# Layer 1's attention begins inside its last in-projection block, and two of layer 2's prefetched units move behind layer 1's last expert matrix

**Profile.** How to read it: one execution, slowest core, us unless ns; L and a number is a source line. 1 busy time by engine, 2 the same in 40 slices (tenths; PEclk the granted TensorE clock), 3 DMA queues, 4 the chain that set the end, 5 groups by cost and what they waited for, 6 DMA issues and landing times.

```text
span 954.7 us, 11823 instructions
## 1 busy us (share of the span) xinstructions
PE 915.4 (96%) x4596; PEld 559.7 (59%) x4596; DVE 398.2 (42%) x836; ACT 309.2 (32%) x631; POOL 159.0 (17%) x220
## 2 busy tenths in 40 slices
PE   3999999999999999999899999999999999999997
PEld 2878766787443444443478777776886344444443
DVE  4666467525121223223748554464434122222123
ACT  4545458714110111112435445464332111111110
POOL 2524323310000000000321344441010000000000
PEclk9999989999999999999999999999899999999999
DMA  9844642279799999999434463454867999999994
GB/s 309 264 132 138 214 135 79 71 275 397 299 422 423 420 423 422 417 410 420 144 97 132 160 186 101 140 138 157 331 264 322 402 423 421 423 421 422 421 422 178
DMA packets 56779, 271.56 MB, mean 284 GB/s; under 512 B 5840, under 2 KB 6080, under 8 KB 32144
## 3 DMA queue, kind: packets, MB, share of 16 engines
q1 hardware_dynamic: 47824, 242.66, 64.3%
q0 software_dynamic: 8896, 28.09, 9.2%
HBM read 260.96 MB, written 9.77 MB: 284 GB/s over the span
## 4 chain that ended last, share of the span: by engine, by line
PE 89%; DVE 4%; DMA 3%; ACT 2%; issue 1%; POOL 1%; SPq 0%; ACTq 0%; DVEq 0%
PE ps L1557 22%; PE ps L1575 12%; PE ps L1114 8%; PE ps L1116 7%; PE ps L1115 7%; PE ps L1589 2%; PE ps L1169 2%; PE ps L1170 2%; PE ps L1590 2%; PE ps L1334 2%; PE ps L1338 2%; PE ps L1254 2%; PE ps L1531 1%; DMA w_raw<-in_diff_w_in 1%; DMA w_raw<-in_moe_w_up 1%; PE ps L1251 1%
## 5 line engine op out<-in xcount | busy, mean ns | idle before, releaser
L1557 PE MATMUL ps<-w_extra,xT 128*64 128x512 f32 x512 | 162.6, 594 | 2.1 <-DMA w_raw<-in_moe_w_up 2.1
L1557 PE MATMUL ps<-w_raw,xT 128*64 128x512 f32 x320 | 142.0, 593 | 0.0
L1114 PE MATMUL ps<-w_hi,hT_hi 128*128 128x512 f32 x224 | 94.4, 421 | 5.9 <-DVE hT_lo L1702 5.6
L1680 DVE TENSOR_TENSOR w_lo<-w_raw,w_hi 128x2048 fp32r<-128x2048 f32 x33 | 75.1, 2287 | 54.8 <-ACT w_hi L769 54.8
L1115 PE MATMUL ps<-w_lo,hT_hi 128*128 128x512 f32 x224 | 89.0, 398 | 0.0
L1116 PE MATMUL ps<-w_hi,hT_lo 128*128 128x512 f32 x224 | 89.0, 397 | 0.0
L1557 PE MATMUL ps<-w_more,xT 128*64 128x512 f32 x192 | 85.1, 594 | 0.0
L1557 PEld LDWEIGHTS ps<-w_raw,xT 128*64 128x64 f32 x320 | 43.2, 137 | 71.2 <-issue 71.2
L1575 PE MATMUL ps<-w_extra,hidT 128*64 128x512 f32 x240 | 82.8, 596 | 0.0
L1557 PEld LDWEIGHTS ps<-w_extra,xT 128*64 128x64 f32 x512 | 50.1, 137 | 51.9 <-issue 51.8
L1575 PE MATMUL ps<-w_raw,hidT 128*64 128x512 f32 x168 | 75.7, 597 | 0.0
(11 more groups left out here) (303 smaller groups left out, 1630.0 us busy)
## 6 DMA issues: line engine op xcount, KB each, us to landing
w_extra<-in_moe_w_up SPq DMA_DIRECT2D x35, 1024.0 KB, 17.0
w_extra<-in_moe_w_down SPq DMA_DIRECT2D x30, 1024.0 KB, 17.8
w_extra<-in_moe_w_gate SPq DMA_DIRECT2D x29, 1024.0 KB, 16.7
w_raw<-in_moe_w_gate SPq DMA_DIRECT2D x25, 1024.0 KB, 16.4
w_raw<-in_moe_w_down SPq DMA_DIRECT2D x21, 1024.0 KB, 15.8
w_raw<-in_fox_w_in SPq DMA_DIRECT2D x16, 1024.0 KB, 5.4
w_raw<-in_moe_w_up SPq DMA_DIRECT2D x15, 1024.0 KB, 13.2
w_more<-in_moe_w_up SPq DMA_DIRECT2D x14, 1024.0 KB, 20.5
```

The lines of the kernel that those rows point to most:

```text
L1114: mm(out, a_hi, b_hi, start=start, stop=False)
L1557: ins = mm(ps[j * CAP:(j + 1) * CAP, bank, :], xT[:, kb, j * CAP:(j + 1) * CAP], buffer(U.slot)[:, k * F:(k + 1) * F], start=(kb == 0), st ...
L1680: v.tensor_tensor(w_lo[:, U.slot, :], w_raw[:, U.slot, :], w_hi[:, U.hslot, :].bitcast(F32), ALU.subtract).then_inc(lo_ready, 1)
```

**Old kernel.**

- time, median of 3 runs: 958.04 us (950.64 to 959.68)
- the profiled execution: its time, its span: 956.53 us, 954.7 us
- TensorE busy, mean granted clock: 915.4 us (96% of the span), 0.987
- VectorE, ScalarE, GpSimd busy: 398.2, 309.2, 159.0 us
- one split of a unit on ScalarE, on VectorE: 1.908, 2.287 us
- DMA: 271.56 MB, mean 284 GB/s
- chain that ended last: TensorE 89%, VectorE 4%, DMA 3%, ScalarE 2%

**Reference program.**

```python
D_MODEL, SEQ, DEC_SEQ, PAST_LEN = 1024, 256, 64, 512
DIFF_HEADS, FOX_HEADS, N_EXPERTS, D_EXPERT = 8, 16, 16, 512

def diff_attention(h, k_past, v_past, w_in, w_out, ...):       # layer 1
    q, k, v = jnp.split(h @ w_in, 3, axis=-1)                  # w_in: 1024 x 3072
    q = rms_norm(q.reshape(b, s, DIFF_HEADS, 2, DIFF_HD), q_gain)
    k = rms_norm(k.reshape(b, s, DIFF_HEADS, 2, DIFF_HD), k_gain)
    ...                                                        # keys, vals: cached rows and new ones
    def probs(c):
        logits = jnp.einsum('bqhd,bkhd->bhqk', q[:, qs:qe, :, c], keys[:, :ke, :, c])
        return masked_softmax(logits * scale + bias, mask)
    diff_map = probs(0) - lam * probs(1)
    o = jnp.einsum('bhqk,bkhe->bqhe', diff_map, vals[:, :ke])
    ...
    return rms_norm(o, subln_gain) * (1.0 - lambda_init) @ w_out, k_rows, v_rows

def hier_moe(t, ...):                                          # ends both layers
    ...                                                        # gates: best group, two experts in it
    for e in range(N_EXPERTS):
        hid = jax.nn.silu(t @ w_gate[e]) * (t @ w_up[e])
        y = y + gates[:, e:e + 1] * (hid @ w_down[e])
    return y
```

**Change tried.** In layer 1's last in-projection block, TensorE adds the transposition of the first cached keys to what it does between the halves (now in bank 6 and no longer in bank 5), and, before the last eight matmuls of the block, it computes the scores of item 1 and transposes the probabilities of item 0. The two banks of the transposed probabilities are exchanged, so that item 0 uses bank 7. The three stay_busy matmuls behind the block are gone in layer 1, and the second head pair's cached keys are transposed one step later. ScalarE and VectorE take the steps of items 0 and 1 into their program for the last block. Apart from that, layer 2's units 2 and 3 are asked for behind the last expert matrix of layer 1, and they are split in layer 2 behind the high and low parts of its normed input, as layer 1 does it.

```diff
--- before.py
+++ after.py
@@ -60,7 +60,7 @@
 MPAIRS = EXPERTS // 2
 GSLOTS = PER_GROUP * CAP
 
-DT_BANKS = [[4, 7], [4, 4]]
+DT_BANKS = [[7, 4], [4, 4]]
 GATE_BANK = 7
 O_BANKS = [[5, 7, 2, 3, 4, 5], [0, 1, 2, 3, 4, 5]]
 FIRST_T = 20
@@ -525,7 +525,7 @@
                     for kind in "gud":
                         if l == 0 and i == MPAIRS - 2 and kind == "d":
 
-                            load_in(1, range(2))
+                            load_in(1, range(1))
                         for half in range(2):
                             for j, U in enumerate(couple(l, i, kind, half)):
                                 if (U.slot >= RAW + HI and U.slot != FREE_SLOT or (l == 1 and U.slot in (4, 5))) and not attention_over:
@@ -538,6 +538,9 @@
                                     ranks_over = True
                                     sp.wait_ge(L["ranks"], BEFORE[l]["ranks"] + 2)
                                 load_unit(U, src_moe(l, 2 * i + j, kind, half))
+                if l == 0:
+
+                    load_in(1, range(1, 2))
 
             for l in range(2):
                 load_in(l, range(2 * l, IN_BLOCKS[l]))
@@ -809,9 +812,8 @@
                     square_in(2)
                 h_high(1)
                 h_high(2)
-                if l == 0:
-                    split_hi(IN[l][2])
-                    split_hi(IN[l][3])
+                split_hi(IN[l][2])
+                split_hi(IN[l][3])
 
                 def evacuate_qk(b, tiles):
                     for t in tiles:
@@ -841,8 +843,29 @@
 
                 probs, dT, DT_BANK = [probs_0, probs_1][l], [dT_0, dT_1][l], DT_BANKS[l]
                 proj = IN[l] + OUT[l]
+                def past_keys(p):
+                    act.wait_ge(L["past_tr"], B["past_tr"] + p + 1)
+                    A_(kT_past[:, p % 2, :], ps[:, 6 if l == 0 and p == 0 else 5, :], ACT.Copy).then_inc(L["past_ev"], 1)
+
+                def copy_dT(j, p, t):
+                    act.wait_ge(L["dT_done"], B["dT_done"] + j + 1)
+                    if j >= 2:
+
+                        act.wait_ge(L["pv_done"], B["pv_done"] + j - 1)
+                    bank, q = ps[:, DT_BANK[j % 2], :], (DEC if l == 0 else P)
+                    if t < 2:
+                        n = KEYS[t] * (1 if l == 0 else 2)
+                        A_(dT[:, j % 2, 0:n], bank[:, 0:n], ACT.Copy).then_inc(L["dT_copied"], 1)
+                    else:
+                        A_(dT[:, j % 2, 0:4 * q], bank[:, 0:4 * q], ACT.Copy)
+                        A_(dT[0:DEC, j % 2, 4 * q:5 * q], new_keys_T(j, l), ACT.Copy).then_inc(L["dT_copied"], 1)
+
+                its = list(items())
                 for b in range(QKV_BLOCKS):
                     kind = in_kind(b)
+                    if l == 0 and b == QKV_BLOCKS - 1:
+                        exps(0, 0)
+                        past_keys(0)
                     split_hi(proj[2 * b + 4])
                     if l == 1 and b == 0:
                         act.wait_ge(fox["f_done"], 1)
@@ -859,7 +882,8 @@
 
                                 act.wait_ge(L["qk_n1"], B["qk_n1"] + 3 * (b - 2) + 3)
                             if l == 0 and b == QKV_BLOCKS - 1:
-                                exps(0, 0)
+                                copy_dT(*its[0])
+                                exps(1, its[1][2])
                             A_(low_rows[:, b % 2, :], acc(b, t)[DEC:P, :], ACT.Copy).then_inc(L["low_moved"], 1)
                             if 1 <= b <= 4:
                                 evacuate_qk(b - 1, (0, 1))
@@ -913,23 +937,6 @@
                         act.wait_ge(L["o_sqd"], B["o_sqd"] + j - 1)
                     A_(o_sq[:, j % 2, :], o[:, t, p * P:(p + 1) * P], ACT.Square, accum_out=ms[0][:, j:j + 1]).then_inc(L["o_sqd"], 1)
 
-                def past_keys(p):
-                    act.wait_ge(L["past_tr"], B["past_tr"] + p + 1)
-                    A_(kT_past[:, p % 2, :], ps[:, 5, :], ACT.Copy).then_inc(L["past_ev"], 1)
-
-                def copy_dT(j, p, t):
-                    act.wait_ge(L["dT_done"], B["dT_done"] + j + 1)
-                    if j >= 2:
-
-                        act.wait_ge(L["pv_done"], B["pv_done"] + j - 1)
-                    bank, q = ps[:, DT_BANK[j % 2], :], (DEC if l == 0 else P)
-                    if t < 2:
-                        n = KEYS[t] * (1 if l == 0 else 2)
-                        A_(dT[:, j % 2, 0:n], bank[:, 0:n], ACT.Copy).then_inc(L["dT_copied"], 1)
-                    else:
-                        A_(dT[:, j % 2, 0:4 * q], bank[:, 0:4 * q], ACT.Copy)
-                        A_(dT[0:DEC, j % 2, 4 * q:5 * q], new_keys_T(j, l), ACT.Copy).then_inc(L["dT_copied"], 1)
-
                 def o_high(i):
                     act.wait_ge(L["o_tr"], B["o_tr"] + i + 1)
                     dst, src = hi_part(oT_hi, i, O_BANKS[l][i])
@@ -940,17 +947,16 @@
                     vw = o[:, t, p * P:(p + 1) * P]
                     A_(vw, vw, ACT.Copy, scale=rr[0][:, j:j + 1]).then_inc(L["o_normed"], 1)
 
-                its = list(items())
-                past_keys(0)
                 if l == 1:
+                    past_keys(0)
                     exps(0, 0)
                 if l == 0:
                     for j, p, t in its:
-                        if j + 1 < len(its):
+                        if 1 <= j and j + 1 < len(its):
                             exps(j + 1, its[j + 1][2])
                         if t == 1 and p + 1 < PAIRS:
                             past_keys(p + 1)
-                        if j >= 1:
+                        if j >= 2:
                             copy_dT(*its[j - 1])
                         if j >= 3:
                             square_head(*its[j - 3])
@@ -1078,9 +1084,6 @@
                     if l == 0 and i == MPAIRS - 2:
                         act.wait_ge(fox["wf_loaded"], 16)
                         A_(w_f_hi[:, :, :], w_f[:, :, :], ACT.Copy).then_inc(fox["wf_hi"], 1)
-                    if l == 0 and i == MPAIRS - 1:
-                        split_hi(IN[1][2])
-                        split_hi(IN[1][3])
                     if i + 1 < MPAIRS:
                         copy_pickT(i + 1)
                         if i + 1 in BY_ROWS[l]:
@@ -1141,7 +1144,7 @@
                         ins = tr(ps[:, banks[i], k * P:(k + 1) * P], block, ident)
                     ins.then_inc(L[done], 1)
 
-            def project(B, units, b, a_hi, a_lo, low, done, free, last_transposes, between=None, early=None):
+            def project(B, units, b, a_hi, a_lo, low, done, free, last_transposes, between=None, early=None, late=None):
 
 
 
@@ -1150,6 +1153,8 @@
                     pe.wait_ge(lo_ready, U.p + 1)
                     hi, lo = unit_parts(U, F)
                     for t in range(TILES):
+                        if half == 1 and t == 2 and late is not None:
+                            late()
                         if b == 0 and half == 0 and t == 2 and B["tr0"]:
                             last_transposes(2)
                         if b == 0:
@@ -1255,37 +1260,20 @@
                         ins = mm(ps[:, s + 1, 0:DEC], q_diag[:, p, :], kT_new[:, p, SEQ:SEQ + DEC], start=True, stop=True)
                     ins.then_inc(L["scores_done"], 1)
 
-                def first_scores():
-
-                    pe.wait_ge(const_loaded, 16)
-                    pe.wait_ge(L["qk_evac"], B["qk_evac"] + 12)
-                    pe.wait_ge(L["v_copied"], B["v_copied"] + 2)
-                    scores(*its[0])
-
-                for b in range(QKV_BLOCKS):
-                    between = forget_logits if l == 1 and b == 0 else key_offsets if l == 1 and b == 3 else first_scores if l == 0 and b == QKV_BLOCKS - 1 else None
-                    early = functools.partial(transpose_qk, b - 2, (2,)) if 2 <= b <= 5 else None
-                    project(B, IN[l], b, hT_hi, hT_lo, "lo0", "proj_done", free_in, last_in, between, early)
-                    if l == 1 and b == 0:
-                        forget_rows_T()
-                    if 1 <= b <= 4:
-                        transpose_qk(b - 1, (0, 1))
-
-
                 probs, dT, DT_BANK = [probs_0, probs_1][l], [dT_0, dT_1][l], DT_BANKS[l]
 
                 def past_keys(p):
                     pe.wait_ge(L[f"k_loaded{p % 2}"], B["k_loaded0"] + 16 * (p // 2 + 1))
-                    if p == 0:
-
-                        pe.wait_ge(L["low_added"], B["low_added"] + QKV_BLOCKS)
-                    else:
+                    if p <= 1 - l:
+
+                        pe.wait_ge(*((L["qk_evac"], B["qk_evac"] + 12) if p == 0 and l == 0 else (L["low_added"], B["low_added"] + QKV_BLOCKS)))
+                    if p >= 1:
                         pe.wait_ge(L["past_ev"], B["past_ev"] + p)
                         if l == 1 and p >= 2:
 
                             pe.wait_ge(L["dT_copied"], B["dT_copied"] + 3 * (p - 2) + 3)
                     for i in range(PTILES):
```

(61 more changed lines are left out.)

**Forecast.** The prediction took TensorE, busy for 96% of the span, to bound the kernel where the change acts. Gains of 4.0, 1.6 and 2.1 us summed to 7.7 us, from 958.0 to 950.3 us, between 944 and 957.

**Outcome.** Run time went down by 0.58%.

The changed kernel takes 950.54 us, median of 20 runs (947.17 to 958.19), beside 957.42 us for the kernel before (20 runs, 950.64 to 963.66). The ratio is 0.9942, with a 95% interval from 0.992 to 0.9964: 5.6 us less by the ratio (3.4 to 7.7), 6.9 us by the medians. In the profiled execution (952.69 us) the span is 950.9 us, TensorE is busy for 913.7 us (96%) at a mean granted clock of 0.987, and the DMA moves the same 271.56 MB.

The account below looks back on a forecast made before the run.

Parts of the forecast that it names:

- The attention's start: Start of layer 1's attention: item 1's transposed probabilities begin 3.5 us after its scores in place of 7.5, gaining 4.0 us.
- The transfers: Layer 1's last pair: up matrices arrive in time with two units fewer ahead in the queue, ending both waits, 2.1 us.
- The clock: Just behind the attention's first waits: 6.5 us at clock 0.51 disappears, gaining 3.2 us, given one half, so 1.6 us.
- The way to a slower kernel: Layer 1's last in-projection block: ScalarE's split delays the bank copy, TensorE waits, clock falls; 963 us, chance of slower 0.05.

**Why the prediction was right, and where one of its steps missed.**

The prediction was 950.3 us, in a range of 944 to 957, as the sum of three gains; the kernel takes 950.54 us, and the ratio to the kernel before is 0.9942 (0.992 to 0.9964). The main cause of the outcome is a shorter line of work on TensorE. Span times mean granted clock, which leaves the cost of half clock out, fell from 941.6 to 937.1 us, by 4.5 us (± 0.6, over 47 and 32 executions). It has two parts of about equal size that add up: with the attention's earlier start alone it fell by 2.2 us (± 0.9), with the later loads alone by 2.5 us (± 0.9).

**The attention's start, forecast at 4.0 us, measured at 2.2 to 2.6.** This is the step that missed, by its size. The way there was right: the scores of item 1 and two transpositions fit into the last in-projection block, and item 1's transposition began 3.9 us earlier, measured from the first scores (11.7 us in place of 15.6). Two of its terms were off and nearly cancelled: what was moved into the block lengthened it by 1.2 us and not by 1.7 (from the first scores to the block's end 9.25 us in place of 8.08), and behind it 2.5 us passed and not 1.8 before that transposition, with a wait of 0.87 us in place of half a microsecond. But the sum stopped counting there. At item 2, the small tile, only 2.6 us were left (14.8 us in place of 17.35). TensorE had got ahead of VectorE and ScalarE: the maxima of item 2's scores waited on VectorE behind the mix of item 1 and the sum of the block's low rows, and TensorE then waited 0.92 us for diag, the diagonal matrix from VectorE by which it mixes item 2's two maps, where before it had waited for nothing. ScalarE had a part in it: its program has item 1's exponentials behind the block's last matmul, and they began 1.2 us after their maxima were ready; what they would give if they stood ahead was not measured. A transposition of cached keys (0.63 us) had also moved from ahead of item 1 to behind it. A start that is moved forward gains what is left when the next engine's line has caught up, and no more.

**The transfers, forecast at 2.1 us, right.** TensorE waited 0.81 and 1.31 us for the up matrices of layer 1's last pair while the DMA ran at some 420 GB/s, near the most that any 4 us of that profile show (436). Two units of 1 MB fewer ahead in the queue took both waits away: the 64 matmuls of that pair's gate and up matrices now run in 13.73 us without a gap, and with the attention's change alone the waits stayed (0.41 and 1.33 us). Nothing paid for it: the splits that moved to layer 2's start fell into idle time of ScalarE and VectorE, and TensorE's waits at that turn are the same 3.0, 0.8 and 0.5 us.

**The clock, forecast at 1.6 us as half of 3.2.** The prediction gave one half to the disappearance of a stretch of half clock just behind the attention's first waits. What half clock cost in all fell by 1.3 us (± 1.5) with the whole change and by 2.1 us (± 1.7) with the attention alone. A gain of 1.6 us lies within both intervals; that there is one at all is shown only by the attention alone, and by an interval that is just clear of zero. One profile would have misled here: the drop that the first profile shows at 127 us was absent from two other profiles of the same instructions (with the loads alone, and with the kernel before run again), which lost 0 and 1.7 us in that region. By the Trainium skill, "TensorE: Matmul & The Clock Gate", Part 1 on the clock gate, the same kernel shows 6, 11 or 14 matmuls at the low clock, depending on the gate's phase when the kernel starts. These three profiles agree that the cost differs from one execution to the next, with 3.4, 1.7 and 0 us lost well behind its start; that the phase at the start decides it, no run here shows. The waits may still have a part in whether the clock falls. Of the four profiles with the waits unfilled and no earlier start, three lost clock there, and of the four with the earlier start or with the waits filled none did; eight profiles don't settle it.

**The way to a slower kernel, forecast at 963 us, did not come about.** The split on ScalarE ended at 115.1 us and the copy that frees the bank for item 1's scores at 115.6, 0.9 us before TensorE came for it at 116.48; there is no wait inside the block.

**Whether the unread matmuls mattered.** Their 1.3 us look like pure gain, and taken alone they aren't. With them taken out of the kernel before, and nothing else, it took 960.81 us, ratio 1.0028 (1.0001 to 1.0054): TensorE waited 0.78 us for ScalarE's copy of the cached keys in their place, and half clock cost 4.1 us more (± 1.7). With 13 more of them in the waits the kernel took 958.25 us, ratio 1.0017 (0.9992 to 1.0042); they ran over the waits, and span times clock rose by 1.7 us (± 0.6). The earlier start does both at once: it fills the waits with matmuls that are needed.

In sum, the terms of 4.0, 1.6 and 2.1 us stand against about 2.2, 1.3 and 2.5 us measured, 7.7 against 6.0. The ratio of the runs gives 5.6 us, the distance of the medians (957.42 to 950.54) 6.9. That the forecast lies within 0.3 us of the median is partly luck: the attention's term was nearly twice too large, and the sum set out from 958.0 us, a median of three that twenty executions put at 957.42, while the distance of the two medians came out 1.3 us above what the ratio gives.

**What to carry to other kernels.**

When work is moved ahead on one engine, count the gain at the point where the next engine in the chain is the one that is late, here one item further on, and not at the first instruction that starts earlier. Useful work moved into a wait takes the place of filler and also leaves the line of work; here filler could be dropped together with the wait that it covered, and not alone. Where executions differ by the clock, average the span times the granted clock over many of them: here it settled parts of 2 us in 12 executions, which the times themselves (0.9991, 0.9957 to 1.0025) did not.

**What the runs showed of the hardware.**

A stretch of half clock falls in different places in executions of the same program: two profiles of the kernel before and one of the same attention start with the later loads lost 3.4, 1.7 and 0 us there, and the cost of half clock over a whole execution of the kernel before was 13.6 us in the mean. Short waits went with more of it: with the unread matmuls left out, TensorE waited 1.18, 0.35 and 0.78 us between 117 and 121 us, the granted clock was 0.50 (1.2 GHz) from 122 to 134 us, and over ten executions half clock cost 4.1 us more in the mean (± 1.7), although the added wait was only 0.78 us.

The first weights, whose transfer leads the chain from 3.1 us on, landed 11.98 to 13.63 us later in the eight profiles, and in each of them the first scores of layer 1's attention stood 93.1 us behind that landing. That alone moves a single profile by up to 1.7 us, so instants of two profiles were compared from a common event (the first scores) and not from the start of the span.
